# Value products of the recurrence in one step with the second pairs

**Profile.** How to read it: one execution, slowest core, us unless ns; L and a number is a source line. 1 busy time by engine, 2 the same in 40 slices (tenths; PEclk the granted TensorE clock), 3 DMA queues, 4 the chain that set the end, 5 groups by cost and what they waited for, 6 DMA issues and landing times. The chain is left out here.

```text
span 2609.4 us, 55071 instructions
## 1 busy us (share of the span) xinstructions
PE 2508.4 (96%) x24405; PEld 1601.8 (61%) x24405; DVE 1081.1 (41%) x2172; ACT 406.7 (16%) x929; POOL 181.1 (7%) x193
## 2 busy tenths in 40 slices
PE   8999999999997799999999998899999999999998
PEld 6658988864556578887487556754343443434534
DVE  3684467225775456785833675431001010010102
ACT  1320100112353320000002434220000000000000
POOL 1000000000003101211100003120000000000000
PEclk9999999999999999999999999999999999999999
DMA  9445466522220123443743240389999999999996
GB/s 332 154 163 176 140 221 226 177 81 97 97 58 4 35 65 129 145 145 108 244 161 127 83 122 4 135 334 369 417 412 414 416 409 417 409 412 416 409 417 274
DMA packets 189501, 584.10 MB, mean 224 GB/s; under 512 B 26000, under 2 KB 41100, under 8 KB 172890
## 3 DMA queue, kind: packets, MB, share of 16 engines
q1 hardware_dynamic: 162899, 511.16, 52.0%
q0 software_dynamic: 16016, 59.04, 6.3%
q10 hardware_dynamic: 10359, 10.47, 1.3%
HBM read 570.89 MB, written 9.76 MB: 223 GB/s over the span
## 5 line engine op out<-in xcount | busy, mean ns | idle before, releaser
L3298 PE MATMUL bank<-work 128*32 128x512 f32 (+1 forms) x4608 | 437.7, 539 | 1.9 <-DMA work<-in_moe_w_up 1.6
L1315 PE MATMUL bank<-normed,weight_ring 128*128 128x256 f32 (+2 forms) x1760 | 362.6, 367 | 5.0 <-PEq L2827 2.2
L1315 PEld LDWEIGHTS bank<-normed,weight_ring 128*128 128x128 f32 x1760 | 308.6, 191 | 56.0 <-issue 16.7
L3298 PEld LDWEIGHTS bank<-work 128*32 128x32 f32 x4608 | 150.3, 110 | 283.8 <-issue 277.2
L1315 PE MATMUL bank<-work,weight_ring 128*128 128x256 f32 (+2 forms) x1104 | 281.9, 415 | 4.4 <-PEq L3021 2.2
L750 PE MATMUL bank<-normed,weight_ring 128*128 128x256 f32 (+1 forms) x832 | 266.2, 480 | 0.0
L1315 PEld LDWEIGHTS bank<-work,weight_ring 128*128 128x128 f32 x1104 | 208.1, 191 | 74.7 <-issue 52.2
L256 DVE SCALAR_TENSOR_TENSOR work<-work,small 128x512 f32<-128x512 f32 x336 | 239.6, 755 | 17.8 <-DMA work<-in_mod_w 11.0
L3517 DVE TENSOR_TENSOR work<-bank,work 128x512 f32<-128x512 f32 (+1 forms) x48 | 27.0, 618 | 511.0 <-PE bank L3298 511.0
L750 PEld LDWEIGHTS bank<-normed,weight_ring 128*128 128x128 f32 x832 | 158.8, 192 | 106.1 <-issue 94.1
L3312 PE MATMUL bank<-work 128*32 128x256 f32 x3072 | 167.6, 379 | 0.1
(11 more groups left out here) (391 smaller groups left out, 2398.2 us busy)
## 6 DMA issues: line engine op xcount, KB each, us to landing
work<-in_moe_w_gate SPq DMA_DIRECT2D x64, 1024.0 KB, 20.0
work<-in_moe_w_down SPq DMA_DIRECT2D x64, 1024.0 KB, 15.0
work<-in_mod_w POOLq DMA_DIRECT2D x48, 1024.0 KB, 5.6
work<-in_moe_w_up SPq DMA_DIRECT2D x64, 768.0 KB, 14.9
weight_ring<-in_w_in SPq DMA_DIRECT2D x40, 1024.0 KB, 5.5
weight_ring<-in_moe_w_up SPq DMA_DIRECT2D x32, 1024.0 KB, 22.9
work<-in_moe_w_up SPq DMA_DIRECT2D x32, 1024.0 KB, 22.4
weight_ring<-in_moe_w_down SPq DMA_DIRECT2D x32, 1024.0 KB, 18.4
```

The source lines that it names most:

```text
L1315: last = nc.tensor.matmul(self.banks(gi)[j][:, to], w[:, k, j * P:(j + 1) * P], a, start=k0 + k == 0, stop=k0 + k == final)
L3298: last = nc.tensor.matmul(self.bank[3 * up + a][g * R:(g + 1) * R, 0:n].rearrange("p (b j) -> p b j", j=R), xg[:, a, k], w[:, g], start=k ...
```

**Starting point.**

- median of 3 runs: 2603.05 us (2602.03 to 2606.86)
- the profiled execution's own time: 2611.27 us
- its span: 2609.4 us
- TensorE (PE) busy: 2508.4 us, 96%
- its weight loads (PEld) busy: 1601.8 us, 61%
- VectorE (DVE) busy: 1081.1 us, 41%
- ScalarE (ACT) busy: 406.7 us, 16%
- GpSimd (POOL) busy: 181.1 us, 7%
- mean granted TensorE clock: 0.991

**Reference program.**

```python
def step(S, inp):
    r_t, w_t, k_t, v_t, z_t, b_t = inp
    s_z = jnp.einsum('ghvk,ghk->ghv', S, z_t)
    S = S * w_t[:, :, None, :] + s_z[..., None] * b_t[:, :, None, :] + v_t[..., None] * k_t[:, :, None, :]
    return S, jnp.einsum('ghvk,ghk->ghv', S, r_t)

_, y = lax.scan(step, jnp.zeros((G, H, dh, dh), jnp.float32), (r, w, k, v, z, b))
```

**Patch.** One `yield` is taken out of the solve's program on TensorE, VectorE and ScalarE. On TensorE the value products (`wsum`) now stand in the same step as the transposes and the second pairs (`xpair`); on VectorE one of two `yield`s in a row goes; on ScalarE the move of the turned tiles and the move of the value products become one step. The solve has 12 steps in place of 13, and from there on the scan's step stands after the inverse products of a level, where it stood after the H products. No instruction is added or left out.

```diff
@@ solve_pe
         last.then_inc(self.xpair.sem, 1)
-        yield
-
         pe.wait_ge(self.xcut.sem, self.xcut.at(s + 1))
         for d in range(2):
             for f in range(2):
```

**After the run.** The kernel needs nearly the same time, 0.28% more.

The changed kernel takes 2613.7 us, the kernel before 2605.34 us beside it; the ratio is 1.0028 with a 95% interval of 1.0019 to 1.0036. The change costs about 7 us. The profiled execution of the changed kernel took 2613.95 us, its span is 2612.1 us; that of before took 2611.27 us with a span of 2609.4 us. These two spans differ by less than the medians. In the stretch between the two recurrences, where no instruction was changed, TensorE waited as long (13.87 us after, 14.00 before) but was busy 4.10 us less for the same work, at a slightly higher granted clock (0.98 against 0.96 in its first 107 us). So the comparison goes by the recurrences alone.

What follows compares the result with a forecast made beforehand. Nothing is computed less; the time was to go through idle TensorE. Gains of 4 and 2 us beside the scan plus 6 us in the first solves made 12, of which 9 were kept: 2594 us, range 2585 to 2603.

Steps and rivals of the forecast that it cites:

- Late steps of the first solve: First solve of each layer: late convolution steps, now behind X's move on ScalarE, leave perhaps 3 us a layer, 6 together.
- Waits for X beside the scan: First layer's three solves beside the scan: filling TensorE's waits for X puts some 8 us within reach.
- Waits for H beside the scan: First layer, four levels in each of three solves: TensorE waits for H without the filler, about 4 us lost.
- Net beside the scan: Solves beside the scan, X gain less H cost: 4 us won in the first layer, 2 us in the second.
- The strongest way to slower: All 24 levels beside a scan: H exposed costs 12 us, X waits save 6: 2609 us; slower chance 0.08.

**Why the prediction was wrong.**

The forecast was 2594 us, 9 us below the median of before that it started from (2603.05 us); the measured time is 2613.7 us, about 7 us slower than the kernel before.

The main cause: in the first solve of each layer no scan runs yet, and late steps of the convolution fill its place. There TensorE now makes the convolution's late products directly ahead of a level's H products. VectorE's order is unchanged: first the move of the late products, then the move of H. So H lies ready in PSUM while VectorE works through late moves that could not start sooner, 1.29 and 1.72 us of them at the second level, and TensorE's next weight load waits 2.99 us. The first solves went from 30.69 to 38.02 us and from 22.24 to 26.46 us. Of these 7.33 and 4.22 us TensorE's waiting is 3.93 and 2.41 us; the other 3.40 and 1.81 us are more busy time for the same products at a lower granted clock.

With TensorE's order alone put back in the first solves, and all else of the change kept, they took 27.98 and 21.38 us and the kernel 2598.1 us beside 2603.14 us for before. With ScalarE's order alone put back there they took 38.60 and 26.59 us and the kernel 2616.96 us. With the change in the first solves alone the kernel took 2611.98 us beside 2606.09 us, and without it there, but everywhere else, 2603.45 us. So TensorE's order in the first solve makes the loss.

Within that order the queue on VectorE is not everything. With each H move put ahead of the late move on VectorE, TensorE's wait for H fell from 6.6 to 1.2 us in the first layer, but other waits took its place: the late products waited for the late moves, and X for late steps on ScalarE. All waits of that solve together stayed at 10.28 us against 10.50, and the kernel took 2608.45 us beside 2606.09. Once the late products stand ahead of H on TensorE, either order on VectorE leaves TensorE waiting.

The Trainium skill, page "PSUM — Partial Sum Buffer", section "Engine vs sequencer instructions", says that the queues of ScalarE, VectorE and GpSimd are strictly first in, first out. By that rule a move whose data has been ready for 2 us still waits its turn; the trace agrees, with the H move starting at 803.21 us, right behind a late move of 1.72 us from 801.57 us.

Point by point:

- **Late steps of the first solve, forecast 3 us a layer won.** This is the step that failed: "each late step now stands behind that level's move". That is true of ScalarE, where X is moved ahead of the late step that used to hold it up, and that part came: TensorE's wait for X in the first layer's first solve fell from 4.1 to 0.7 us. What the step left out is that the same late steps thereby came directly ahead of the next level's H products on TensorE, while on VectorE their moves had stood ahead of its H move all along. The wait for H in that solve rose from 0.5 to 6.6 us, and in the second layer from nothing that the profile lists to 3.8 us. The late moves stood in the trace of before, with 1.23 and 1.75 us for two of them, but were off the path there, running beside the inverse products, and were not priced for the new place.
- **The size of that gain.** Even with TensorE's order put back TensorE waited only 1.18 and 0.90 us less in the first solves than before, not 3 us a layer. The first solve of the first layer did become 2.7 us shorter (30.69 to 27.98), which looks like the forecast, but 1.53 us of it are busy time at a granted clock of 1.00 against 0.89, for which the forecast had no term. Part of the gain came back at the end of the solve, where the convolution's last step on ScalarE now stands ahead of the last X move: the weight load of the next solve's pairs waited 1.45 and 1.05 us for X, where it had waited 0.22 and 0.16.
- **Clock.** The forecast had no term for it. TensorE's longer busy time is 3.40 and 1.81 us of the first solves' loss, at a mean granted clock of 0.82 and 0.87 where it had been 0.89 and 1.00. In the first layer two groups of four late products, at 3.45 and 3.78 us where they had taken 1.96 and 1.98, are 3.29 us of it. With TensorE's order put back the clock was 1.00 in both solves.
- **Waits for X beside the scan, forecast 8 us won in the first layer.** Right in size: with the first solve in its old order they fell from 9.7 to 2.1 us.
- **Waits for H beside the scan, forecast 4 us lost in the first layer.** Right in size: 3.7 us.
- **Net beside the scan, forecast 6 us in both layers.** This failed too: with this part of the change alone the ratio was 0.9994 (0.9984 to 1.0004), and 6 us would be 0.9977. Weight loads' waits for issue, which name no releaser, rose from 7.8 to 10.4 us in the first layer and from 7.6 to 10.6 in the second. What they are was not isolated; that such a stall could before lie hidden beside a wait for X, and now stands by itself, is only argued.
- **The strongest way to slower** was put at H beside the scan. The direction was right and the place wrong: that place costs nothing on balance.

**What to carry to other kernels.**

Where engines' programs are interleaved from step generators, taking out one step moves one engine's order against the others', and an empty step on one engine means that its own order does not move at all. Before shifting a filler from one wait to another, follow its whole chain: its products on TensorE bring a move on another engine, and that move stands in the queue ahead of the next thing TensorE will wait for, so a filler with moves like those here (1.29 and 1.72 us, one behind the other) does not belong directly ahead of products whose own move is waited for. Look at every use of the step, the prologue too: in the prologue here the same change was a gain on ScalarE and a larger loss on TensorE, and only putting each engine's order back by itself told them apart.

**What the runs showed of the hardware that was not expected.**

More waiting came with nearly as much again in busy time: in the two first solves together TensorE waited 6.3 us more and was busy 5.2 us more for the same instructions, at the lower granted clock. In the kernel before, the first layer's first solve ran at a granted clock of 1.00 up to 805.58 us and at 0.54 from there to its end, after the weight load at 805.58 us had waited 2.11 us. After the change the clock was 1.00 up to 796.14 us and 0.64 in the next 13 us, after a wait of 1.97 us at the first level (weight load at 795.04 us), so that both groups of late products fell into the slow part.

The waits do not settle the clock, though. By their sum in this solve, 10.50 us went with a mean of 0.82, 10.28 us, in other places, with 0.91, 6.57 us with 0.89 and 5.39 us with 1.00 (the changed kernel, the one with H moved first, the kernel before, the one with TensorE's order put back). And with ScalarE's order put back the same weight load had waited the same 1.97 us, yet the late products behind it took 1.99 us, as at the full clock. What in the pattern of the waits decides was not isolated.
